# Pool's low part of a score chunk waits for VectorE's dots of a later period

### What is the reference?

```python
def block(args):                       # xt: tokens, et: their experts, gt: gates
    xt, et, gt = args
    u = expert_u[et]
    act = jax.nn.gelu(jnp.einsum('td,tkd->tk', xt, u), approximate=False) * gt
    return jnp.einsum('tk,tkd->td', act, expert_v[et])
```

### Which lines change?

Before each low part of the one-hot stage, Pool waits for the high part of the same chunk (as `u_low` does itself) and then until `rows_used` has reached the number of dots that VectorE makes in the periods 0 to k + 1 (all 48 at the end).

```diff
@@ in Pool's program, the one-hot stage @@
             pool.wait_ge(u_split, EARLY + 2)
             for k in range(BESIDE):
+                pool.wait_ge(u_hi, EARLY + 3 + k)
+                pool.wait_ge(rows_used, dots_beside(min(k + 2, BESIDE)))
                 u_low(EARLY + 2 + k)
                 for g in range(NG + dots_beside(max(0, k - 1)), NG + dots_beside(k)):
                     gather(g)
```

### Where does the old version spend its time?

How to read it: one execution, slowest core, us unless ns; L and a number is a source line. 1 busy time by engine, 2 the same in 40 slices (tenths; PEclk the granted TensorE clock), 3 DMA queues, 4 the chain that set the end, 5 groups by cost and what they waited for, 6 DMA issues and landing times.

```text
span 1646.8 us, 24330 instructions
## 1 busy us (share of the span) xinstructions
PE 1600.9 (97%) x8784; PEld 1407.7 (85%) x8784; DVE 1349.8 (82%) x2642; ACT 763.4 (46%) x1316; POOL 786.5 (48%) x440
## 2 busy tenths in 40 slices
PE   6999999999999999999999999999999999999998
PEld 4678787787999998999999899999999888888886
DVE  7448576874978788999998698888879889888887
ACT  3365656534543444666765333333333334333334
POOL 0233333344467566566676355555545655333331
PEclk9999999999999999999999999999999999999999
DMA  8333435132343433688889999999989999999992
GB/s 332 128 128 116 167 115 179 64 141 90 117 150 125 155 117 116 215 321 315 323 338 406 387 385 364 358 348 352 362 318 352 355 398 400 393 363 379 373 358 95
DMA packets 141677, 432.19 MB, mean 262 GB/s; under 512 B 13584, under 2 KB 58640, under 8 KB 135696
## 3 DMA queue, kind: packets, MB, share of 16 engines
q1 hardware_dynamic: 88592, 265.61, 43.8%
q0 software_dynamic: 41472, 151.01, 24.3%
q10 hardware_dynamic: 11520, 14.42, 2.4%
HBM read 389.31 MB, written 41.68 MB: 262 GB/s over the span
## 4 chain that ended last, share of the span: by engine, by line
PE 63%; DVE 27%; DMA 4%; issue 4%; POOL 2%; ACT 1%; SPq 0%; DVEq 0%; ACTq 0%
PE bank L1020 29%; PE bank L722 11%; PE bank L964 10%; PE bank L903 5%; DVE rows L1648 4%; DVE hot_j L1774 3%; DVE hot_i L1766 3%; DMA u_raw<-euT 2%; DVE hot_j L1769 2%; DMA rows<-ev,idx 2%; DVE arena L1726 1%; DVE slots L1659 1%; DVE arena L1684 1%; DVE arena L1676 1%; PE bank L800 1%
## 5 line engine op out<-in xcount | busy, mean ns | idle before, releaser
L964 PE MATMUL bank<-h_split,u_split 128*128 128x352 f32 x3072 | 518.1, 325 | 8.3 <-DVE u_split L1642 6.6
L964 PEld LDWEIGHTS bank<-h_split,u_split 128*128 128x128 f32 x3072 | 496.4, 189 | 16.3 <-DVE u_split L1642 7.7
L1020 PE MATMUL bank<-v_late,a_late 128*128 128x512 f32 x1440 | 326.7, 389 | 2.7 <-DVE a_late L1820 2.7
L1020 PEld LDWEIGHTS bank<-v_late,a_late 128*128 128x128 f32 x1440 | 270.3, 188 | 58.9 <-issue 2.9
L622 POOL DMA_INDIRECT rows<-ev,idx x128 | 179.5, 1402 | 218.4 <-DVE row_sum L1757 192.2
L622 POOL DMA_INDIRECT rows<-eu,idx x128 | 185.8, 1452 | 147.1 <-DVE dots L1648 121.9
L605 POOL TENSOR_TENSOR u_split<-u_raw,u_split 128x1024 fp32r<-128x1024 f32 x72 | 173.7, 2416 | 168.6 <-ACT u_split L1228 168.5
L595 POOL TENSOR_TENSOR block_split<-arena,block_split 128x1024 fp32r<-128x1024 f32 x48 | 120.9, 2520 | 261.9 <-ACT block_split L1084 261.9
L1020 PE MATMUL bank<-v_split,a_split 128*128 128x512 f32 x864 | 204.0, 389 | 0.3
L1020 PEld LDWEIGHTS bank<-v_split,a_split 128*128 128x128 f32 x864 | 160.9, 188 | 30.9 <-issue 0.9
L1757 DVE SCALAR_TENSOR_TENSOR row_sum<-rows,agate,row_sum 128x1024 f32<-128x1024 f32 x127 | 162.6, 1280 | 7.2 <-DMA rows<-ev,idx 3.3
(11 more groups left out here) (277 smaller groups left out, 2371.2 us busy)
## 6 DMA issues: line engine op xcount, KB each, us to landing
u_raw<-euT SPq DMA_DIRECT2D x128, 512.0 KB, 8.3
v_raw<-ev SPq DMA_DIRECT2D x128, 512.0 KB, 7.2
arena<-w_blocks SPq DMA_DIRECT2D x50, 512.0 KB, 3.7
arena<-w_ada SPq DMA_DIRECT2D x12, 2048.0 KB, 8.6
gates_scratch<-stage SPq DMA_DIRECT2D x24, 1024.0 KB, 12.6
gates<-gates_scratch SPq DMA_DIRECT2D x32, 768.0 KB, 10.5
gelu_scratch<-gelus ACTq DMA_DIRECT2D x80, 176.0 KB, 3.9
gelus<-gelu_scratch SPq DMA_DIRECT2D x80, 176.0 KB, 8.7
```

Source lines behind the costliest of these rows:

```text
L964: last = pe.matmul(ps[6 + b][:, 0:TE], us[:, b, wp, k * P:(k + 1) * P], hs[:, xp, k, 0:TE], start=(k == 0 and q == 0), stop=(k == DC - 1 a ...
L1020: last = pe.matmul(ps[2 * t + f][:], a[:, ap, t * P:(t + 1) * P], v[:, vp, f * 512:(f + 1) * 512], start=(first and q == 0), stop=True, sk ...
```

### What were the times without the change?

| what | value |
|---|---|
| time, median of 3 runs | 1646.28 us (1644.84 to 1649.08) |
| the profiled execution: its own time, its span | 1649.01 us, 1646.8 us |
| PE, PEld, DVE, ACT, POOL busy, share of the span | 97%, 85%, 82%, 46%, 48% |
| 800 to 850 us: PE, DVE, ACT, POOL busy | 48.93, 49.94, 34.14, 30.98 us |
| granted TensorE clock, mean of the span | 0.993 |
| `hot_i` equality test on VectorE (L1766), median | 0.676 us |
| low part on Pool (L605), median | 2.402 us |

### Did it help?

New time over old: 1.137, so slower.

The kernel takes 1872.55 us (median, 1871.04 to 1874.51) against 1646.62 us before: a ratio of 1.137, with a 95% interval of 1.135 to 1.139, or 226 us more. The profiled execution has a span of 1869.2 us.

What follows compares the result with a forecast made beforehand. The prediction took TensorE to set the one-hot stage's pace until the change closed a chain of 11.5 us a period, 5.0 us more; 165 us over about 33 periods, less some 5 us, gave 1807 us, range 1782 to 1835 us.

Steps and rivals of the forecast that it cites:

- TensorE sets the pace, and VectorE, though it lags, makes it wait seldom: One-hot stage before the change: TensorE's products run in 35 periods of 6.44 us, waiting only 7.8 us for tiles.
- The lag becomes a dependence; each period is one closed chain: One-hot stage: scores, first hot product, one-hot tiles, dots, low part and next scores follow one another in each period.
- The links add up to a period of 11.5 us, with the scores at 4.11 us: One-hot stage: the closed chain's links sum to 11.5 us a period, 5.0 us more than before; scores are 4.11 us.
- 165 us for 33 periods, and 5 us back at the end: One-hot stage: about 33 of 36 held-back parts see the chain, 165 us; VectorE leaving without lag returns some 5 us.
- The other terms: Chain links besides scores: first product 1.16 us, low part 2.42, tiles 1.75, dots about 1.65, hand-overs some 0.4.
- The other side, 1639 us, if the dots were done early enough anyway: One-hot stage: no holding back, stretched dots and TensorE's 7.8 us of waits vanish, giving 1639 us; chance of faster 0.02.

### Why was the prediction right about the chain and wrong about the time?

**The main cause** of the 226 us is that the new wait closes a chain inside one period of the one-hot stage (36 periods, one chunk of scores in each). TensorE's scores of a period need Pool's low part, this waits for the dots of the period just before, these stand in VectorE's program behind one-hot tiles that wait for TensorE's first product of that same period, and this product comes after its scores. What had run side by side on three engines runs in a row, and a period takes 12.83 us instead of 6.44 us. Of the 223.4 us that the stage gained, 72.4 us are scores slowed by a lower clock, which the idle time in the chain brought on. With the wait moved to the dots one period earlier, and nothing else changed, the kernel took 1649.9 us against 1648.2 us before. With the wait kept and one tile moved behind the dots, it took 1716.1 us.

- *TensorE sets the pace, and VectorE, though it lags, makes it wait seldom.* Right, and more so than the 7.8 us of waits that the prediction read: that figure adds the weight loads' idle time to that of the matmuls, which alone waited 3.4 us. VectorE's work in the stage fell by 25 us, both with the change and with the wait one period earlier, and in neither did that make the kernel faster. The dots that a low part on Pool had stretched, to 3.2 us at most, filled time in which VectorE was not what the stage waited for. On them, the Trainium skill, page "SBUF — State Buffer", section "Who interferes with whom", says that a VectorE instruction with two SBUF inputs contends with a GpSimd instruction that reads SBUF. The trace agrees: the longest dot took 3257 ns before and 1227 ns with the low part held behind the dots.
- *The lag becomes a dependence; each period is one closed chain.* Right, link by link: after the change VectorE waits in 33 periods for TensorE's one-hot product, 237.6 us, and TensorE for the low part, 153.9 us over the span.
- *The links add up to a period of 11.5 us, with the scores at 4.11 us.* This step failed, in the term for the scores. It took them at the time that they have when TensorE hardly stops, and put nothing down for the clock. With TensorE idle for 3.2 to 5.9 us ahead of the scores in each period, the granted clock of the stage falls from 1.00 to 0.78, and the scores take 5.4 to 6.9 us: 72.4 us more busy time over the kernel. The Trainium skill, page "TensorE: Matmul & The Clock Gate", section "What's actually happening", states that the array's clock is 1.2 GHz when idle or cold and 2.4 GHz when busy. The trace agrees: single score matmuls took 318 to 662 ns in the stage, 318 to 408 ns before, and the granted clock was 0.50 in the first 4 us of the scores that started at 806.5 us, after 4.78 us of idle time. That the idle time is the cause was shown by filling it: with 18 extra matmuls a period the kernel took 1825.7 us and 53.1 of the 72.4 us went; in the same run the scores took 6.07 and 6.83 us behind the two periods left unfilled and 4.13 us behind the next, filled one.
- *165 us for 33 periods, and 5 us back at the end.* The other terms held to about a tenth: the stage grew by 223.4 us, and without the 72.4 us of slow scores that is 151 us for the 165 us forecast. The 5 us were a miss, as nothing came back behind the stage: from its last one-hot product to the end it is 755.2 us, before 753.9 us.
- *The other side, 1639 us, if the dots were done early enough anyway.* It did not happen. Even with the wait one period earlier, where TensorE hardly waited for a low part (3.2 us in the stage), the saved stretches brought nothing that could be measured. The 7.8 us that this figure takes off count the overlapping weight loads too; the matmuls' 3.4 us was the figure to take off.

So the forecast of 1807 us, 1782 to 1835 us, is close to what the chain alone would have cost. An estimate is 1800 us (1872.6 less 72.4) to 1806 us (1825.7, with the extra matmuls, less the 19.3 us of slow scores still left there). That it is so close is luck in part: the chain's other terms were 14 us too long in sum and the 5 us taken off did not come. The measured 1872.6 us is the chain and the clock.

### What carries over to other kernels?

A wait that names a step of another engine brings along all that stands ahead of that step in that engine's program; follow it back, and if it returns to the waiting chain within one period, add the links up, as their sum is the new period. Here one period more of distance took the whole cost away. And where a change makes TensorE wait for some microseconds in every period, do not cost its own work at its full-clock time without asking what the clock will do: here the slower clock was a third of the loss.

### What did the runs show of the hardware that was not expected?

- The length of the idle time alone did not say what it cost. With the change, scores took 6.82 us (at 692.5 us) and 5.41 us (at 845.8 us) after 4.78 us of it each time; with the extra matmuls ahead, 5.67 us after 3.04 us and 4.13 us after 3.05 us, and even 1.9 us was followed by 5.67 us in some periods and by 4.13 us in others. The one-hot products behind them took 2.84 us for 24 matmuls throughout, as in the kernel before.
- Extra matmuls whose results nobody reads made a kernel faster, 1825.7 us for 1872.6 us, because they kept TensorE's clock up while it had nothing else to do: the granted clock of the stage was 0.94 for 0.78.
- A row gather issued by Pool took 8.4 us (median) from issue to landing in the kernel after, for 128 of the 160 gathers that the dots read, as the row below shows. With one tile moved behind the dots and the wait kept, VectorE waited 36.0 us for such rows in the last ten periods of the stage; whether more than five buffers would spare that was not tried.

```profile
rows<-eu,idx POOLq DMA_INDIRECT x128, 8.4
```
